# A three-stage decoder kernel: one more TensorE matmul per attention head, and gather, down product and turn of the picks in another order in the expert loop

**Profile.** The page is one execution under the profiler, slowest core; times in us unless marked ns, Lnnn a source line. Parts: engine busy times, 40 slices in busy tenths (PEclk is TensorE's granted clock), DMA queues, the critical chain, the costliest instruction groups (busy, mean ns, idle before and its releaser), DMA issues. The chain is left out here.

```text
span 1731.2 us, 24273 instructions
## 1 busy us (share of the span) xinstructions
PE 1704.5 (98%) x9858; PEld 1308.9 (76%) x9858; DVE 866.7 (50%) x1403; ACT 657.6 (38%) x925; POOL 135.6 (8%) x194
## 2 busy tenths in 40 slices
PE   9999999999999999999999999999999999999997
PEld 6888889999888888999898875555549987555553
DVE  6566564444647565444469654322245965432223
ACT  4456443333454544333344522221134452222111
POOL 1020001111102000111111000000001100000000
PEclk9999999999999999999999999999999999999999
DMA  8534545553644544555366148999966614899993
GB/s 308 181 138 145 185 154 190 181 188 122 241 149 146 170 170 163 181 192 194 114 219 193 50 155 350 419 415 421 421 232 206 191 50 165 333 420 422 421 421 152
DMA packets 151678, 396.67 MB, mean 229 GB/s; under 512 B 19984, under 2 KB 84496, under 8 KB 126992
## 3 DMA queue, kind: packets, MB, share of 16 engines
q1 hardware_dynamic: 151568, 395.18, 61.6%
HBM read 394.10 MB, written 1.05 MB: 228 GB/s over the span
## 5 line engine op out<-in xcount | busy, mean ns | idle before, releaser
L815 PE MATMUL ps<-split,split 128*128 128x256 f32 (+3 forms) x1872 | 630.9, 337 | 2.0 <-DVE split L793 0.8
L819 PE MATMUL ps<-split,split 128*128 128x256 f32 (+3 forms) x1872 | 627.8, 335 | 0.6 <-DVE split L2109 0.6
L816 PE MATMUL ps<-split,split 128*128 128x256 f32 (+3 forms) x1872 | 623.8, 333 | 0.0
L793 DVE TENSOR_TENSOR split<-ring,split 128x2048 fp32r<-128x2048 f32 x137 | 314.6, 2304 | 256.1 <-ACT split L786 256.1
L815 PEld LDWEIGHTS ps<-split,split 128*128 128x128 f32 x1872 | 351.8, 188 | 37.0 <-issue 1.7
L819 PEld LDWEIGHTS ps<-split,split 128*128 128x128 f32 x1872 | 352.0, 188 | 36.6 <-DVE split L2109 2.0
L816 PEld LDWEIGHTS ps<-split,split 128*128 128x128 f32 x1872 | 353.1, 189 | 33.3 <-issue 0.5
L786 ACT ACTIVATE split<-ring 128x2048 fp32r<-128x2048 f32 x137 | 262.1, 1915 | 280.1 <-PE ps L819 272.9
L2703 DVE SCALAR_TENSOR_TENSOR arena<-arena,ps 128x256 f32<-128x256 f32 x32 | 15.4, 480 | 168.3 <-ACT arena L2035 132.8
L808 DVE TENSOR_TENSOR split<-ring,split 128x1536 fp32r<-128x1536 f32 (+3 forms) x44 | 80.7, 1851 | 28.5 <-ACT split L802 28.3
L802 ACT ACTIVATE split<-ring 128x1536 fp32r<-128x1536 f32 (+3 forms) x44 | 67.7, 1547 | 70.2 <-PE ps L819 67.2
(11 more groups left out here) (262 smaller groups left out, 1995.6 us busy)
## 6 DMA issues: line engine op xcount, KB each, us to landing
ring<-in_w_in SPq DMA_DIRECT2D x52, 1024.0 KB, 4.9
ring<-in_w_gate_up SPq DMA_DIRECT2D x44, 1024.0 KB, 5.3
ring<-in_expert_w_gate SPq DMA_DIRECT2D x32, 1024.0 KB, 8.9
ring<-in_expert_w_up SPq DMA_DIRECT2D x32, 1024.0 KB, 11.0
ring<-in_expert_w_down SPq DMA_DIRECT2D x32, 1024.0 KB, 10.6
ring<-in_w_down SPq DMA_DIRECT2D x22, 1024.0 KB, 4.8
ring<-in_w_in SPq DMA_DIRECT2D x28, 768.0 KB, 4.4
high<-in_expert_w_gate SPq DMA_DIRECT2D x16, 1024.0 KB, 7.9
```

What stands on the lines that cost most here:

```text
L793: nc.vector.tensor_tensor(split(slot), slot, split(high[:, n % HIGH, :]), ALU.subtract).then_inc(low_done.sem, 1)
L815: nc.tensor.matmul(acc, sh, mh, start=start, stop=False)
L816: nc.tensor.matmul(acc, *second, start=False, stop=False)
L819: return nc.tensor.matmul(acc, *third, start=False, stop=stop)
```

**Old kernel.**

| | before |
|---|---|
| median of 3 runs | 1734.26 us (1733.33 to 1734.74) |
| profiled execution, its own time | 1733.33 us |
| its span | 1731.2 us |
| TensorE busy | 1704.5 us, 98% |
| VectorE, ScalarE, GpSimd busy | 866.7, 657.6, 135.6 us |
| mean granted TensorE clock | 0.996 of full |
| DMA | 396.67 MB, mean 229 GB/s, 421 GB/s in the slices of the experts |

**Computes.**

```python
def second_block(x, ...):
    for l in range(DEPTH):                                  # DEPTH = 2
        mix = hybrid_mixer(x, tabs, ...)                    # 8 + 4 + 4 heads: scores, softmax, times v
        x = layer_norm(DEEPNORM_ALPHA * x + mix, ...)
        moe = hier_moe(x, ...)
        x = layer_norm(DEEPNORM_ALPHA * x + moe, ...)

def hier_moe(x, rg_w, rg_b, re_w, re_b, w_gate, w_up, w_down):
    ...                                                     # one group of 4 a token, the top 2 of its 8 experts
    for g in range(N_GROUPS):                               # w_gate, w_up: 1024x256, w_down: 256x1024 each
        h = jax.nn.silu(jnp.einsum('td,edf->tef', t, w_gate[g])) * jnp.einsum('td,edf->tef', t, w_up[g])
        y = y + jnp.einsum('tef,efd->td', h * gate[:, g, :, None], w_down[g])
```

**Modification.** Heads: `keep_running(acc, 1)` goes ahead of the scores of every head, not of the first three alone. Experts: the first gather part of a duo moves into the middle of `gate_up2`; the second stays behind the turn of the hidden rows (ahead of it for duo 0); `turn_picks` goes behind `down2`; all later gather parts use PSUM bank 1, where before the second used bank 3; ScalarE evicts the first part ahead of the SiLU, and VectorE copies the turned picks behind the two halves of Y. Second norm: the loop over the two token tiles makes centring and output of one tile before those of the other.

```diff
             if four < FOURS:
-                out += [(("xg", pass_, four, d % 2 * 2 + f), 1 + 2 * f) for f in range(2)]
+                out += [(("xg", pass_, four, f), 1) for f in (d % 2 * 2, d % 2 * 2 + 1)]
...
                     acc = claim2(("S", j, 0), l)
-                    if j < 3:
-                        keep_running(acc, 1)
+                    keep_running(acc, 1)
...
                     acc = claim2(("S", j, part), l)
+                    if part == 0:
+                        keep_running(acc, 1)
... (gate_up2)
                         for k in range(KT):
                             if d == 0 and k % 2 == 0:
                                 evicted(0, k // 2)
+                            if k == KT // 2 and four + 1 < FOURS:
+                                pe.wait_ge(pT_in.sem, pT_in.at(lp, d + 1))
+                                gather(four + 1, 2 * of_four)
... (down2)
-                            if half == 1 and d // 2 + 1 < FOURS:
-                                evicted(d // 2 + 1, 2 * (d % 2) + 1)
... (TensorE, loop over the duos)
                         gate_up2(d)
-                        if four + 1 < FOURS:
-                            pe.wait_ge(pT_in.sem, pT_in.at(lp, d + 1))
-                            gather(four + 1, 2 * of_four)
-                            if d > 0:
-                                scatter(d - 1)
+                        if d == 0:
+                            evicted(1, 0)
+                            gather(1, 1)
+                            turn_hidden(0)
+                        elif four + 1 < FOURS:
+                            scatter(d - 1)
                             turn_hidden(d)
+                            evicted(four + 1, 2 * of_four)
                             gather(four + 1, 2 * of_four + 1)
                         else:
                             scatter(d - 1, 0, 2)
                             turn_hidden(d)
                             scatter(d - 1, 3, 3)
+                        down2(d)
                         if d < DUOS - 1:
                             if four + 1 < FOURS:
-                                evicted(four + 1, 2 * of_four)
+                                evicted(four + 1, 2 * of_four + 1)
                             else:
                                 pe.wait_ge(pT_in.sem, pT_in.at(lp, d + 1))
                             turn_picks(d + 1)
-                        down2(d)
... (ScalarE)
+                        if four + 1 < FOURS:
+                            gathered(four + 1, 2 * of_four)
                         acc = content_p("gu", d)
...
                         nc.scalar.activation(sg[:, d % 2, :], acc[:, 0:EH], ACT.Silu).then_inc(g2_silu.sem, 1)
-                        if four + 1 < FOURS:
-                            gathered(four + 1, 2 * of_four)
... (VectorE: turned_picks(d + 1) goes from ahead of the two halves of Y to behind them)
... (second_norm)
-                    dve.wait_ge(mean_in.sem, mean_in.at(l, TT))
                     for t in range(TT):
+                        dve.wait_ge(mean_in.sem, mean_in.at(l, t + 1))
                         nc.vector.scalar_tensor_tensor(out=centred[:, t, :], ...)
-                    for t in range(TT):
                         dve.wait_ge(centred_in.sem, centred_in.at(l, t + 1))
```

More of the change, by code:

```diff
@@ L2707, in moe_pass @@
                             gathered(four + 1, 2 * of_four + 1)
-                        if d < DUOS - 1:
-                            turned_picks(d + 1)
                         for half in range(2):
@@ L2715, in moe_pass @@
                                                     ALU.subtract).then_inc(y_low.sem, 1)
+                        if d < DUOS - 1:
+                            turned_picks(d + 1)
                         if pass_ == 0 and d in (1, 3):
```

**Predicted.** The prediction took TensorE to bound the heads and the experts. Its terms, 5 us (heads) + 12 us (borders) + 2 us (duos 0 and 14), made 19 us; as borders may partly hide, it forecast 1750 us, range 1741 to 1758 us.

**After the run.** Slower: a run takes 1.5% more time than it did.

The changed kernel takes 1759.44 us (median of 4 runs, 1757.1 to 1760.42) against 1733.8 us before: 25.6 us slower, a ratio of 1.0147 (95% interval 1.013 to 1.0165). It is the direction that was forecast, 1.4 us beyond the upper end of the range.

What follows compares the result with a forecast made beforehand.

Steps and rivals of the forecast that it cites:

- TensorE's queue sets the time of both stages: Heads and experts: TensorE is busy in nearly every slice at full granted clock, so any added queue length is paid for.
- The price of a border: Experts: changes between side-by-side 64-column and 128-column work, one costly pair a duo before, three after; 12 us more in all.
- the way back: Experts: the return from 128-column work to side-by-side 64-column work, estimated at 0.05 us.
- The way into 128 columns: Experts: the passage from gate and up into the gather, read from the trace as costing 0.2 us a border.
- borders may partly hide: Experts: the allowance for which 1750 us was forecast although the terms summed to 19 us.
- 13 more matmuls a layer in the heads: Heads: 26 x 0.23 = 6 us, less small waits on softmax that they fill, so about 5 us more.
- Duo 0 and duo 14: Experts: nothing left in duo 0, little in duo 14, to cover ScalarE's hidden-row copy; about 2 us for both layers.
- The second norm's new order: Second norm: the new order was taken to cost nothing.
- The rival, by which the kernel would have become faster: Experts: border steps are partly eviction waits the new order covers; 0.4 us less in 28 duos, 1728 us; faster 0.07.

**Why the prediction was right in its direction and short in its size.**

**The main cause.** In the expert loop the change takes a duo from one costly pair of passages between side-by-side 64-column matmuls and 128-column ones to three: the gather cuts gate and up in two, and the turn of the picks stands alone between down and the next gate and up. A duo went from 15.18 to 15.86 us with the arithmetic unchanged, 17.5 us in 26 duos. Putting the gather back behind gate and up brought the kernel from 1759.44 to 1750.13 us; putting the picks back ahead of down, with the PSUM bank and VectorE's order that go with it, to 1746.31 us. And one idle 128-column matmul in the middle of gate and up made the kernel before 8.25 us slower than two 64-column ones at the same place with the same operand type, 0.26 us in each of 32 duos.

The Trainium skill, "TensorEngine Tiling (Array Packing)", section Key Properties, states that a change of tiling mode drains TensorE, while a change of tile within a mode does not. The traces agree: 0.26 us for the pair of borders round an idle 128-column matmul, and none round 64-column ones.

The Trainium skill, "TensorE: Matmul & The Clock Gate", section "Step-by-step: what each phase is for", has the weights of the next matmul load while the present one runs. Inside a mode the trace agrees, with the load 0.43 us ahead of its matmul; at the border it starts with its matmul, after 0.81 us in which no load runs.

**That TensorE's queue sets the time of both stages** held. It stays busy at full granted clock (1.00 in the duos and in the heads), shows no wait for weights, and each lengthening of its queue that an experiment undid came back in the time.

**The price of a border: 0.2 us into the 128 columns, 0.05 us back, two more pairs, so 0.4 to 0.5 us a duo and 12 us in all.** This step failed, in its size, and the part of it that failed is the way back. The way into 128 columns was read from the trace and held: 0.10 us before the first gather matmul and 0.11 to 0.12 us after it; the two more of these a duo, into the gather and from down into the picks, cost 0.37 us, where 0.4 us was reckoned. The way back was an estimate; the one that nearly every duo of the kernel before has, picks to down, shows 0.05 us, but its last 128-column matmuls are tiny. Out of a gather it measured 0.09 us before the first pair and 0.05 us after it, 0.14 us, and the new order has that way twice, into the second half of gate and up and into down: 0.28 us a duo where 0.1 us was reckoned. A duo grew by 0.67 us, not 0.4 to 0.5, and over 26 duos by 17.5 us, not 12. Besides, the forecast of 1750 us (1741 to 1758) lay some 3 us under its own sum of 19 us, on the thought that borders may partly hide; in the steps none did. These two, 5.5 and 3 us, are most of the 9 us or so between the forecast and 1759.44 us.

**13 more matmuls a layer in the heads, about 5 us.** Right in kind, a little high: 4.2 us by the two traces, and 4.1 us came back when the matmuls were taken out again. They cost 1.5 us less than 26 x 0.22 us. A wait of 0.3 us a layer for ScalarE, which the heads of the kernel before show, is gone; where the other 0.9 us went is not shown.

**Duo 0 and duo 14, about 2 us.** Too small: 3.4 us in the two layers together. In duo 0 TensorE now waits 0.56 us for ScalarE's copy of the hidden rows, which the second gather part and the picks used to cover, and pays for the borders besides; duo 14, whose picks also moved, costs 0.5 us a layer.

**The second norm's new order, taken as nothing.** No trace shows a cost that is clear of scatter. The two traces differ by 0.9 us more at the end and 0.4 us less where the first layer hands over to the second. But from the start of the last down matmul to the end of the span, four traces with the old order (before, and before with an idle matmul in each duo, in three places) took 14.8 to 15.9 us and four with the new one 15.4 to 15.8 us, and at the handover the granted clock had fallen in the trace of before (last section). Timeline of VectorE at the end, after:

```profile
1747.17 1.28 DVE L2763 SCALAR_TENSOR_TENSOR H<-arena 128x1024 f32<-128x1024 f32 x1 [0.92 <-POOL arena L2904]
...
1748.38 1.28 DVE L2757 SCALAR_TENSOR_TENSOR arena<-H,arena 128x1024 f32<-128x1024 f32 x1
...
1749.83 1.41 DVE L2763 SCALAR_TENSOR_TENSOR H<-arena 128x512 f32<-128x512 f32 x2 [0.18 <-DVE arena L2757]
```

VectorE now stands idle 0.92 us for GpSimd's power before the first tile's output and only then centres the second tile (L2757), where before it had centred both in that time. This part was not tried alone.

**The rival, by which the kernel would have become faster: that the steps at the borders are really waits for evictions which the new order covers.** It fell: the new order made the steps more numerous, and a matmul without any new wait, placed inside gate and up, shows the same steps.

**What to carry to other kernels.**

When TensorE is the limit, the order of its queue has a price even if no operand is late: count the places where the width of the weights changes and price both directions from the steps between starts, at neighbours like the new ones. Keep work of one tiling together, and fill gaps inside it with matmuls of the same tiling. A filler, a matmul whose result nobody reads, is paid for in most of its time when the queue runs full: 0.16 us each in the heads (4.2 us for 26), of the 0.22 us to the next matmul.

**What the runs showed of the hardware that was not expected.**

Whether a short filler costs its time or more than twice that is a matter of the width around it: added once to each duo of the kernel before, it lengthened duos 1 to 13 by 0.22 us on average beside other 128-column work, by 0.23 us inside the 64-column work at its own width, and by 0.47 us there at 128 columns.

The granted clock fell in the profiled execution of before in two places between busy stages. One is the join of the two layers, 0.72 and 0.85 of full in the two windows of 4 us from 1292 us, after waits of 1.2 and 2.1 us; the trace after has waits of 1.2, 1.1 and 1.5 us there and kept 1.00. The other is the routing of the second layer, a few microseconds behind a wait of 0.8 us that the trace after has too; busy time by windows of that kernel (window, length, busy times of the engines with counts, granted clock, DMA share, GB/s):

```profile
1465.00:1470.00 5.00, 5.00 (x33) 3.63 (x33) 3.52 (x15) 1.45 (x3) 0.00 (x0) 0.78 0.99 418
```

A run of 14 matmuls of ones there took 4.88 us, where the same 14 take 3.19 us in the first layer and, after, in both; the routing from there to the experts came out 1.3 us longer. The profile after kept the full clock in the same place. In the traces of all six other kernels that were run the routing of one layer at least came out longer, by 1.2 to 3 us, so two traces of one kernel may differ by a microsecond or two that no edit caused.
